# A differential attention stage with lambda, mask, second root, first norm and softmax scale each computed in another place

## The edit

Five parts, all in or for the attention. Lambda is computed on VectorE and ScalarE in the first block's mixer, beside its gates. The causal mask becomes one more row of the small product that makes the bias rows (a 33rd row of the one-hot matrix times a row of large negative values), and the 128 columns that were copied on chip are fetched by a second DMA. The second root takes its mean square from one fused operation, so that one reciprocal gives the product of both factors; the first factor's own reciprocal comes later. The first norm's values (the residual) are made on GpSimd in two operations for each of 8 tiles, between its subtractions. When two maps are combined, the first is not multiplied by 1/s0; the second is multiplied by -lam s0/s1, and 1/s0 is applied per row by ScalarE when it squares and copies a head's output.

```diff
--- before.py
+++ after.py
@@ -93,13 +93,13 @@
     onehot = np.zeros((P, 384), np.float32)
     for b in range(BUCKETS):
         onehot[b] = (bucket == b) & (dist >= 0)
+    onehot[BUCKETS] = dist < 0
     k = np.arange(S)
-    causal = np.where(P - k[None, :] + q[:, None] >= 0, 0.0, NEG)
     after = np.where(k[None, :] >= q[:, None], 0.0, NEG)
     sel = np.zeros((P, ML_H, P), np.float32)
     for h in range(ML_H):
         sel[h, h, :] = 1.0
-    parts = {"onehot": onehot, "causal": causal, "after": after, "sel": sel.reshape(P, -1)}
+    parts = {"onehot": onehot, "after": after, "sel": sel.reshape(P, -1)}
     at, cols = {}, 0
     for n, v in parts.items():
         at[n] = (cols, v.shape[1])
@@ -368,7 +368,7 @@
         relt = sm("relt", [P, 8])
         lamv = sm("lamv", [P, 4, 64])
         lam = sm("lam", [P, 8])
-        stat = sm("stat", [P, 40])
+        stat = sm("stat", [P, 48])
         bif = sm("bif", [4, 2])
         wg2 = sm("wg2", [P, KD, 2 * ML_H])
         wba = sm("wba", [P, KD, 4 * HD])
@@ -434,7 +434,6 @@
         tz = at("tz", [P, 8, 384], F32, big + 32 * KB)
         sc2 = [at(f"sc2_{i}", [P, 2, 384], F32, big + (44 + 3 * i) * KB) for i in range(2)]
         aa = [at(f"aa{i}", [P, 384], F32, big + 50 * KB + 1536 * i) for i in range(2)]
-        a1t = at("a1t", [P, 384], F32, big + 53 * KB)
         aT = [at(f"aT{i}", [P, 384], F32, big + x * KB) for i, x in enumerate((55, 80, 82, 84))]
         otm = at("otm", [P, 2, 8, P], F32, big + 57 * KB)
         junk = at("junk", [P, 2, P], F32, big + 65 * KB)
@@ -638,6 +637,16 @@
                     for kt in range(k):
                         pool.tensor_tensor(w_lo[half][:, kt, :], src[:, kt, :], w_hi[half][:, kt, :].bitcast(F32),
                                            ALU.subtract).then_inc(low_ready(n, h)[0], 1)
+                if plan.key[n][0] == "aqkv" and 4 <= AQKV.index(plan.key[n][1]) < 8:
+                    if AQKV.index(plan.key[n][1]) == 4:
+                        pool.wait_ge(s("first_rstd"), 1)
+                    c = AQKV.index(plan.key[n][1]) - 4
+                    for k in (2 * c, 2 * c + 1):
+                        g = prm[:, NRM["final"] + k:NRM["final"] + k + 1]
+                        pool.tensor_scalar(hT[:, k, :], hT[:, k, :], g, None, ALU.mult).then_inc(s("first_gain"), 1)
+                    for k in (2 * c, 2 * c + 1):
+                        pool.wait_ge(s("first_gain"), k + 1)
+                        pool.tensor_tensor(hT[:, k, :], hT[:, k, :], rstd, ALU.mult).then_inc(s("first_h"), 1)
 
         @block.tensor
         def _(pe):
@@ -808,7 +817,8 @@
             mod_sums(2)
             mod_sums(3)
             pe.wait_ge(s("bias_in"), 32)
-            pe.matmul(bank(6)[0:8, 0:384], relt[0:BUCKETS, :], onehot[0:BUCKETS, :], start=True, stop=True)\
+            pe.wait_ge(s("mask_row"), 1)
+            pe.matmul(bank(6)[0:8, 0:384], relt[0:BUCKETS + 1, :], onehot[0:BUCKETS + 1, :], start=True, stop=True)\
                 .then_inc(s("brow_ps"), 1)
             for p in range(2):
                 ada_sums(p)
@@ -1543,6 +1553,8 @@
                             .then_inc(s("beta_ready"), 1)
                         act.activation(tk(TE, 16), abc[:, 0:2, :].rearrange("p a b -> p (a b)"), ACT.Exp)\
                             .then_inc(s("a_exps"), 1)
+                        act.wait_ge(s("a_lam"), 1)
+                        act.activation(lam[:, 2:4], lam[:, 0:2], ACT.Exp).then_inc(s("a_elam"), 1)
                         act.wait_ge(s("sp_abs"), 1)
                         link(act.activation(tk(TAB), tk(TAB), ACT.Exp, scale=-1.0))
                         act.activation(tk(TAB), tk(TAB), ACT.Ln, bias=cc[:, 2:3]).then_inc(s("sp_ln"), 1)
@@ -1690,9 +1702,10 @@
                         act.wait_ge(s("a_o"), h)
                     o = bank(product_bank(h))[:, 0:S].rearrange("p (t c) -> p t c", t=2)
                     for t in range(2):
-                        c = 16 + 8 * t + h
-                        act.activation(junk[:, t, :], o[:, t, :], ACT.Square, accum_out=stat[:, c:c + 1])
-                    act.copy(otm[:, :, h, :], o).then_inc(s("a_o"), 1)
+                        c, i = 16 + 8 * t + h, stat[:, 32 + 2 * h + t:33 + 2 * h + t]
+                        act.activation(junk[:, t, :], o[:, t, :], ACT.Square, scale=i, accum_out=stat[:, c:c + 1])
+                        op = act.activation(otm[:, t, h, :], o[:, t, :], ACT.Copy, scale=i)
+                    op.then_inc(s("a_o"), 1)
 
                 def roots(part):
                     act.wait_ge(s("a_o"), 4 * part + 4)
@@ -1705,17 +1718,17 @@
                         act.activation(a_hl[part][:, 2 * b:2 * b + 2, 0, :], two(OUT_BANKS[part][b]), ACT.Copy, scale=lam[:, 6:7])\
                             .then_inc(s("a_uhi"), 1)
 
-                act.dma_start(tz[:, :, 0:S], bass.AP(tensor=bias_dram.tensor, offset=P - 1,
-                                                     ap=[[384 - 1, P], [384 * P, 8], [1, S]]))\
-                    .then_inc(s("tz_in"), 16)
-                act.wait_ge(s("a_lam"), 1)
-                act.activation(lam[:, 2:4], lam[:, 0:2], ACT.Exp).then_inc(s("a_elam"), 1)
+                for part, o, n in ((tz[:, :, 0:S], P - 1, S), (tz[:, :, S:S + P], 2 * P - 1, P)):
+                    act.dma_start(part, bass.AP(tensor=bias_dram.tensor, offset=o,
+                                                ap=[[384 - 1, P], [384 * P, 8], [1, n]])).then_inc(s("tz_in"), 16)
                 first = plan.slab[("aqkv", 0)]
                 ahead(first)
                 ahead(first + 1)
-                norm("attn")
+                act.wait_ge(s("ss_ready"), NORMS.index("attn") + 1)
+                act.activation(rms, bank(2)[:, 0:S], ACT.Identity, scale=1.0 / D, bias=cc[:, 0:1]).then_inc(s("first_ms"), 1)
                 act.wait_ge(s("second_ss"), 1)
-                act.activation(mt[:, 1, :], mt[:, 0, :], ACT.Sqrt, scale=1.0 / D, bias=cc[:, 0:1]).then_inc(s("rms2_ready"), 1)
+                act.activation(mt[:, 1, :], mt[:, 0, :], ACT.Sqrt, scale=1.0 / D).then_inc(s("rms2_ready"), 1)
+                act.activation(rms, rms, ACT.Sqrt).then_inc(s("rms_ready"), 1)
                 table(ACT.Exp)
                 ahead(first + 2)
                 exps(0)
@@ -1889,6 +1902,7 @@
             dve.memset(cc[:, 0:1], EPS)
             dve.memset(cc[:, 1:2], 0.0)
             dve.memset(cc[:, 2:3], 1.0).then_inc(s("cc_set"), 1)
+            dve.memset(relt[BUCKETS:BUCKETS + 1, :], NEG).then_inc(s("mask_row"), 1)
 
             def ahead(n):
                 if n >= LAST or by_pool(n + 1):
@@ -2212,6 +2226,9 @@
                     dve.memset(b[:, :, 0:2], 0.0)
                     dve.memset(b[:, :, S + 2:S + 4], 0.0)
                 dve.memset(cc[:, 3:4], 0.0).then_inc(s("pads_zero"), 1)
+                dve.wait_ge(s("small_in"), 16 * 7)
+                link(dve.tensor_tensor(lamv[:, 0:2, :], lamv[:, 0:2, :], lamv[:, 2:4, :], mul))
+                dve.tensor_reduce(lam[:, 0:2], lamv[:, 0:2, :], AX.X, add).then_inc(s("a_lam"), 1)
                 pieces = fill_pieces(FIRST + FILL)
                 for i in range(HEADSTART):
                     next(pieces)
@@ -2219,6 +2236,10 @@
                         gates()
                     if i == 4:
                         decay_rows(0)
+                        dve.wait_ge(s("a_elam"), 1)
+                        link(dve.tensor_tensor(lam[:, 4:5], lam[:, 3:4], lam[:, 2:3], sub))
+                        link(dve.tensor_scalar(lam[:, 4:5], lam[:, 4:5], -LAMBDA_INIT, None, add))
+                        link(dve.tensor_scalar(lam[:, 6:7], prm[:, SUBLN:SUBLN + 1], 1.0 - LAMBDA_INIT, None, mul))
                     if i == 7:
                         dve.wait_ge(s("gs_ready"), 1)
                         dve.wait_ge(s("eg_ready"), 1)
@@ -2495,28 +2516,16 @@
                 return dve.tensor_tensor(dst, two(b), r[:, None, :].broadcast_to([P, 2, S]), mul).then_inc(bank_free[b], 1)
 
             def attention():
-                dve.wait_ge(s("small_in"), 16 * 7)
-                link(dve.tensor_tensor(lamv[:, 0:2, :], lamv[:, 0:2, :], lamv[:, 2:4, :], mul))
-                dve.tensor_reduce(lam[:, 0:2], lamv[:, 0:2, :], AX.X, add).then_inc(s("a_lam"), 1)
+                summed("attn", 3)
                 ahead(plan.slab[("aqkv", 0)])
-                summed("attn", 3)
                 ahead(plan.slab[("aqkv", 0)] + 1)
-                root("attn")
-                link(dve.tensor_tensor(mt[:, 0, :], bank(2)[:, S:2 * S], rstd, mul))
-                dve.tensor_tensor(mt[:, 0, :], mt[:, 0, :], rstd, mul).then_inc(s("second_ss"), 1)
+                dve.wait_ge(s("first_ms"), 1)
+                dve.scalar_tensor_tensor(mt[:, 0, :], rms, EPS * D, bank(2)[:, S:2 * S], mul, add).then_inc(s("second_ss"), 1)
                 dve.wait_ge(s("rms2_ready"), 1)
-                link(dve.reciprocal(sil[:, 0, :], mt[:, 1, :]))
-                link(dve.tensor_tensor(sil[:, 1, :], sil[:, 0, :], rstd, mul))
```

(38 more changed lines are left out.)

## The program it belongs to

```python
h   = rmsnorm(rmsnorm(h, norm_final), attn_norm)          # two norms in a row
q, k, v = split(h @ w_in)                                 # q, k: 8 heads x 2 maps x 64; v: 8 heads x 128
lam = exp(sum(lq1 * lk1)) - exp(sum(lq2 * lk2)) + lambda_init
logits = q @ k.T * 64 ** -0.5 + rel_table[t5_causal_bucket(dist)]
logits = where(dist >= 0, logits, -inf)                   # dist = query - key
p = softmax(logits)                                       # two maps, p[0] and p[1]
o = (p[0] - lam * p[1]) @ v
o = rmsnorm(o, subln_w) * (1 - lambda_init)               # over the 128 columns of a head
h = rmsnorm(h_before, norm_final) + o @ w_out
```

## The kernel as it stood

| what | value |
|---|---|
| median of 3 runs | 1462.38 us (1461.26 to 1464.34) |
| the profiled execution | span 1462.3 us |
| TensorE busy (PE) | 1381.9 us, 95% |
| VectorE busy (DVE) | 907.1 us, 62% |
| ScalarE busy (ACT) | 713.0 us, 49% |
| GpSimd busy (POOL) | 726.6 us, 50% |
| GpSimd w_lo subtraction, 128x256 (L639) | 800 times, mean 939 ns; idle before them 718.5 us |
| chain that ended last | PE 79%, DVE 13%, ACT 4%, issue 2%, DMA 1% |
| PE busy from 828 to 970 us, the attention | 121.64 of 142 us |
| the same from 866 to 896 us | 30.00 of 30 us |

### Its profile

The page is one execution under the profiler, slowest core; times in us unless marked ns, Lnnn a source line. Parts: engine busy times, 40 slices in busy tenths (PEclk is TensorE's granted clock), DMA queues, the critical chain, the costliest instruction groups (busy, mean ns, idle before and its releaser), DMA issues.

```text
span 1462.3 us, 28264 instructions
## 1 busy us (share of the span) xinstructions
PE 1381.9 (95%) x11769; PEld 1246.5 (85%) x11769; DVE 907.1 (62%) x1348; ACT 713.0 (49%) x1143; POOL 726.6 (50%) x805
## 2 busy tenths in 40 slices
PE   6999998999999898999999899789999999999998
PEld 3788886798988888978888789778899999888998
DVE  3788634676978347577555577666643585676533
ACT  1655532665545333445555545545543466555442
POOL 0677653332333223556656444346665544566653
PEclk8999999899999999999999999999999999999999
DMA  8888687653333443467555643445556544455651
GB/s 308 297 271 262 222 301 253 147 156 117 101 104 120 143 146 99 159 205 231 190 181 183 209 144 116 134 126 174 187 192 198 173 127 134 152 188 182 200 189 42
DMA packets 234445, 258.19 MB, mean 177 GB/s; under 512 B 8457, under 2 KB 211663, under 8 KB 234319
## 3 DMA queue, kind: packets, MB, share of 16 engines
q1 hardware_dynamic: 230272, 252.35, 52.8%
q10 hardware_dynamic: 4047, 4.04, 1.4%
HBM read 253.75 MB, written 2.62 MB: 175 GB/s over the span
## 4 chain that ended last, share of the span: by engine, by line
PE 79%; DVE 13%; ACT 4%; issue 2%; DMA 1%; DVEq 0%; SPq 0%; ACTq 0%
PE ps L696 34%; PE ps L690 22%; PE ps L692 11%; DVE w_lo L1899 3%; PE ps L942 2%; PE ps L657 1%; ACT w_hi L1302 1%; DVE arow L1924 1%; PE ps L669 1%; PE ps L986 1%; DVE mt L2149 1%; DMA raw<-in_w_ada 1%; DVE sil L2149 1%; PE ps L731 1%; DVE sil L1999 1%
## 5 line engine op out<-in xcount | busy, mean ns | idle before, releaser
L639 POOL TENSOR_TENSOR w_lo<-raw,w_hi 128x256 fp32r<-128x256 f32 x800 | 726.1, 939 | 718.5 <-ACT w_hi L1302 718.5
L1302 ACT CAST w_hi<-raw 128x1024 fp32r<-128x1024 f32 (+1 forms) x408 | 411.4, 1045 | 191.3 <-PE ps L696 113.1
L690 PE MATMUL ps<-u_hl,w_hi 128*128 128x512 f32 x1216 | 427.8, 396 | 8.7 <-DVE w_lo L1899 4.7
L1899 DVE TENSOR_TENSOR w_lo<-raw,w_hi 128x1024 fp32r<-128x1024 f32 x204 | 276.3, 1355 | 137.3 <-ACT w_hi L1302 135.7
L696 PE MATMUL ps<-u_hl,w_hi 128*128 128x256 f32 x1856 | 351.1, 290 | 7.5 <-DVE yaf L2129 2.7
L692 PE MATMUL ps<-u_hl,w_lo 128*128 128x256 f32 x1216 | 339.6, 279 | 0.0
L696 PEld LDWEIGHTS ps<-u_hl,w_hi 128*128 128x128 f32 x1856 | 292.5, 194 | 17.8 <-issue 8.1
L690 PEld LDWEIGHTS ps<-u_hl,w_hi 128*128 128x128 f32 x1216 | 227.9, 187 | 65.7 <-issue 13.3
L696 PE MATMUL ps<-u_hl,w_lo 128*128 128x256 f32 x928 | 264.1, 285 | 0.0
L692 PEld LDWEIGHTS ps<-u_hl,w_lo 128*128 128x128 f32 x1216 | 229.3, 189 | 0.3 <-issue 0.2
L696 PE MATMUL ps<-mid_hl,w_hi 128*128 128x256 f32 x1024 | 182.6, 282 | 0.0
(11 more groups left out here) (370 smaller groups left out, 1564.5 us busy)
## 6 DMA issues: line engine op xcount, KB each, us to landing
raw<-in_mlp_w SPq DMA_DIRECT2D x64, 1024.0 KB, 5.2
raw<-in_w_ffn_up SPq DMA_DIRECT2D x44, 1024.0 KB, 5.0
raw<-in_w_ada SPq DMA_DIRECT2D x36, 1024.0 KB, 6.3
raw<-in_w_in SPq DMA_DIRECT2D x30, 1024.0 KB, 5.1
raw<-in_w_ffn_down SPq DMA_DIRECT2D x16, 1024.0 KB, 5.3
raw<-in_attn_w_in SPq DMA_DIRECT2D x12, 1024.0 KB, 5.0
raw<-in_mlstm_w_in SPq DMA_DIRECT2D x12, 1024.0 KB, 5.1
raw<-in_w_ffn_down SPq DMA_DIRECT2D x8, 768.0 KB, 4.6
```

Source lines behind the costliest of these rows:

```text
L639: pool.tensor_tensor(w_lo[half][:, kt, :], src[:, kt, :], w_hi[half][:, kt, :].bitcast(F32), ALU.subtract).then_inc(low_ready(n, h)[0], 1)
L690: pe.matmul(two(b - 10 + m), x, z, start=(first and kt == ks.start), stop=False, skip_group_check=True)
L1302: act.copy(w_hi[t % HALVES][:, 0:k, :], src).then_inc(hi_ready, 1)
L1899: dve.tensor_tensor(w_lo[half][:, 0:k, :], src, w_hi[half][:, 0:k, :].bitcast(F32), sub)\
```

## On the chip

Run time went down by 1.0%.

The changed kernel takes 1447.87 us (1446.03 to 1448.64, 4 runs), the kernel before, timed beside it, 1461.82 us (1461.0 to 1464.34, 4 runs). The ratio is 0.9896, 95% interval 0.9881 to 0.9912: faster by 1.0%, twice what was forecast and outside the range given.

The account below looks back on a forecast made before the run. TensorE, busy 95%, was taken to set the time, with gaps at the attention's start mostly ended by VectorE's chain. 1.4 + 1.0 + 2.3 + 3 - 0.7, about 7 us gained, gave 1455.3 us, range 1450.5 to 1460.0.

Parts of the forecast that it names:

- TensorE's 4.5 us wait for the sums: Start of the attention: ScalarE's table load of 1.28 us and lambda's short activation leave, so about 1.4 us go.
- the first eviction and the first combination: Attention's start: eviction some 2.7 us sooner, its 1.0 us wait gone; combination about 6 us earlier, covering its 2.3 us.
- 3 us in heads 4 to 7: Later gaps of the attention: part of VectorE's savings on first norm and a1t products, counted as 3 us, an estimate.
- The mixer: Carries lambda, about 1 us of small VectorE and ScalarE work on a partly exposed chain: 0.7 us lost.
- The strongest rival: Attention: GpSimd's added work delays low parts, slows VectorE; mixer's additions fully exposed; about 1466 us; slower given 0.04.

## Review

### Why the forecast of 7 us was half of the gain

**Main cause.** The change made the kernel faster by 1.0% (1461.82 to 1447.87 us, ratio 0.9896, interval 0.9881 to 0.9912). Of the 14.0 us between the medians 11.1 us lie in the attention (164.5 us before and 153.4 us after, between the same two matmuls of one trace each), and all of it between its first slab and the transposes of the first combination and their clock: from the sums to there VectorE and ScalarE work one serial chain that TensorE waits for at each link, and the change shortened several links at once. Up to the second slab 7.9 us became 1.7 us (4.5 us of it the wait for the sums of squares, 1.7 us the squares themselves, which had run at 1.2 GHz), the second slab with the first eviction 7.1 became 5.9 us, the stretch to the first combination 16.5 became 13.9 us, and the 21 matmuls behind it 4.1 became 2.5 us, as TensorE no longer ran them at 1.2 GHz. That is 6.2 + 1.2 + 2.6 + 1.6 = 11.6 us; the rest of the attention took 0.5 us longer (107.9 and 108.4 us).

**The step that failed: TensorE's 4.5 us wait for the sums was priced at 1.4 us.** The forecast took only lambda's table load and activation off it. It passed over two exchanged lines of the diff: the squares are now added up ahead of the weight subtraction, so they no longer wait for ScalarE's rounding at all. With that order put back in the changed kernel TensorE waited 2.9 us again, where it otherwise waits for nothing. So of the 4.5 us the order is worth 2.9 us once lambda is out of the way, and lambda's move 1.6 us, near the 1.4 us of the forecast. The order alone, put into the kernel before with lambda left in place, removed the whole wait.

**Left out: what follows a wait.** The forecast put no term on the clock. Behind the wait of 4.5 us the squares ran at 1.2 GHz, and so did the stretch behind the first combination. The granted clock (the column before the last two) is 0.59 and 0.57 of full speed there in the kernel before, as a mean of the 4 us:

```profile
838.00:842.00 4.00, 2.94 (x7) 2.40 (x8) 2.67 (x2) 1.60 (x2) 4.00 (x5) 0.59 0.01 2
...
866.00:870.00 4.00, 4.00 (x23) 4.00 (x23) 3.72 (x7) 1.83 (x3) 2.47 (x4) 0.57 0.72 247
```

and 1.00 behind the first combination in the changed kernel:

```profile
851.00:854.00 3.00, 2.97 (x25) 2.97 (x26) 2.42 (x4) 2.42 (x5) 3.00 (x3) 1.00 0.98 304
```

Each such stretch cost about 1.5 us, an estimate from the 21 matmuls behind the first combination (4.1 against 2.5 us). In the Trainium skill, page "TensorE: Matmul & The Clock Gate", section "What's actually happening", the clock is gated to half when the array has been idle and comes back under load. The traces agree in the two levels, but not every wait brought it on, nor only the longest: behind 2.3 us ahead of the first combination it fell, and behind the 2.9 us of the old order in the changed kernel it stayed at 2.4 GHz. The attention had three such stretches before, at 838, 866 and 917 us; the changed kernel has two others, at 926 and 953 us.

**Right in size: the first eviction and the first combination.** The forecast gave 1.0 us and 2.3 us for them, and 1.2 us and 2.6 us came. But its reason was thin: it called the combination 6 us earlier and thus covered, where the changed kernel still waits 0.2 us for it. With the bias pass and the copy back on VectorE, 3.7 us of work, the stretch up to the first combination was 3.3 us longer, and the attention 3.9 us, 157.3 against 153.4 us. So TensorE had almost no slack there.

**Wrong: 3 us in heads 4 to 7.** The forecast counted them for the first norm and the products that VectorE no longer makes. With the first norm and the old combination back in the changed kernel the attention was 1.5 us longer, of which 0.4 us lay at the first combination and 1.1 us in the later heads, although VectorE had 6.3 us for the norm and 8.7 us for the products to do again. Between 866 and 896 us TensorE had no gap, as the forecast said; in the later heads most waits have other ends (2.0 us for ScalarE's copy of the transposes, 1.5 us for the eviction of a slab, 1.1 and 1.3 us at the output), and they are the same in both kernels. What the change did there: TensorE's waits for the later combinations fell from 3.7 to 2.2 us, one for a slab's eviction grew from 0.2 to 0.9 us, and the clock took 1.5 us back, as the kernel before has one stretch at 1.2 GHz and the changed one two. So instead of a gain of 3 us this part became 0.5 us longer.

**The mixer.** It was charged 0.7 us. Of two versions of the changed kernel with the same time at 1.2 GHz there, the one with lambda back in the attention was 0.4 us shorter from the mixer to the attention, so lambda costs at most that. In all, the stages from the mixer to the attention got 0.4 us shorter: in the last 40 us ahead of the attention the changed kernel and four of its versions are 0.5 us shorter than the kernel before and its two versions with the new order, for a reason that stays open.

**The strongest rival was wrong.** The forecast held it for the likeliest way to a slower kernel that GpSimd's added work delays its low parts and slows VectorE. GpSimd's 16 operations take 15.0 us (0.93 us for each of eight, 0.99 us for each of the others) and fit its gaps; none of TensorE's waits in the attention is ended by GpSimd. Beside them two of VectorE's subtractions took 1.45 us instead of 1.2 us, in a stretch in which TensorE had no gap; its other operations there were no longer than without.

**No part is the cause alone.** The new order alone, in the kernel before, gave 0.7 us in the attention (ratio 0.9988, interval 0.9971 to 1.0006): the wait for the sums went, that for the first eviction grew from 1.0 to 3.5 us, and the time at 1.2 GHz grew from 10.2 to 17.1 us, without which the order would have given 3.7 us by the estimate. With the single reciprocal besides, 6.3 us were gained (ratio 0.9957), and a wait of 1.9 us for VectorE's reading of the first scores was new. Taken out of the changed kernel singly, the order costs 1.8 us (3.3 us with the clock's part taken off), the bias pass 3.9 us, the norm and combination together 1.5 us, lambda 1.0 us less the mixer's 0.4 us. With the clock's part taken off these add up to 9.7 us, and the whole change is worth 9.6 us in the attention; as measured they add up to 8.2 of 11.1 us. So the clock is a large part of why single gains do not add up, within the estimate's uncertainty of about 1 us. The single reciprocal was not taken out of the changed kernel; its worth there is open.

**What stays open.** From the mixer to the end the traces give 12.1 us (0.4, 11.1 and 0.6), the medians 14.0 us, and the interval of the ratio begins at 12.9 us. The clock explains part of the rest. The four executions of the changed kernel had a mean granted clock of 0.9857, the 32 of the kernel before in two later sessions one of 0.9837; 0.0012 of this is the attention's shorter time at 1.2 GHz, and the remaining 0.0008 make about 0.9 us, at the 1.1 us for each 0.001 that executions of one kernel show among each other. About 1 us is not placed. The scatter itself is large: by 125 us the profiled executions of the eight kernels lay up to 6.1 us apart, with a mean clock from 0.66 to 1.00 between 22 and 46 us, and in the mixer, where their code is the same, the kernel before with the new order and the single reciprocal took 4.4 us less than the kernel before.

A table load of ScalarE took 1.28 us in each trace, which is also what the Trainium skill gives for the load itself in "ScalarE: Activation LUTs", section "What ACT_TABLE_LOAD costs". The drain of about 1.38 us that it adds for every switch does not show here: in the kernel with the new order alone an activation ends at 834.23 us, the load runs from 834.26 us, and the next activation starts at 835.55 us.

### What to carry to other kernels

Where the bottleneck engine waits several times in a row on one serial chain, price the chain as a whole: a shortened link moves a part of the wait to the next one (2.5 of 4.5 us here), and the wait that is left can bring a stretch at the lower clock that costs as much as was saved. Look at the waits and at the granted clock apart before a change is called worthless. Read every moved line of a diff as a change of order on its engine, above all one that lets work pass an item that waits for another engine. And compare the same instruction's start in two traces, so that what the change did stands apart from the scatter of the program's start.

### What was not expected of the hardware

- The same addition on VectorE (128x512, both inputs in SBUF, the on-chip memory) took 0.69 us with GpSimd idle and 1.22 us with GpSimd subtracting beside it.
- ScalarE's Identity needed no table change: with the exponential's table in place it ran at once, and only the square root behind it brought a load. This agrees with the Trainium skill, page "ScalarE: Activation LUTs", section "Table sets: the hidden batching unit", by which cheap functions are in every set. The timeline of ScalarE in the kernel before with the new order and the single reciprocal:

```profile
831.86 0.46 ACT L1717 ACTIVATE rms<-ps,cc 128x256 f32<-128x256 f32 x1
832.34 1.28 ACT L1719 ACT_TABLE_LOAD   x1
833.63 0.42 ACT L1719 ACTIVATE mt<-mt 128x256 f32<-128x256 f32 x1
```

- In the kernel with the order alone a wait of 3.5 us was followed by 7 us at a granted clock of 0.51 (847 to 854 us), though TensorE was busy for 6.4 of them.
